# The top-k threshold search of a sparse-attention layer: per-tile small instructions with one SBUF tensor input

**Trace summary.** How to read it: one execution, slowest core, us unless ns; L and a number is a source line. 1 busy time by engine, 2 the same in 40 slices (tenths; PEclk the granted TensorE clock), 3 DMA queues, 4 the chain that set the end, 5 groups by cost and what they waited for, 6 DMA issues and landing times.

```text
span 3050.6 us, 46235 instructions; the slowest of 8 cores (3037.8 to 3050.6 us)
## 1 busy us (share of the span) xinstructions
PE 2225.7 (73%) x14573; PEld 1367.0 (45%) x14573; DVE 1736.8 (57%) x3131; ACT 1559.9 (51%) x2719; POOL 1090.3 (36%) x931
## 2 busy tenths in 40 slices
PE   1000749898989798886687979798989898883867
PEld 0000627464646373642435645555555453632525
DVE  1000083848696979889300445567787979899000
ACT  2212455556556565654454555555656554743542
POOL 0221045353535241442322535353435251422433
PEclk9999869898989899898797979898979898896988
DMA  6998516565545463543245655565544553531345
GB/s 179 309 315 287 171 49 208 184 203 186 188 161 192 145 187 118 174 137 104 90 138 178 209 194 188 192 196 185 195 158 164 179 170 122 190 111 69 125 152 200
DMA packets 141039, 526.45 MB, mean 173 GB/s; under 512 B 15361, under 2 KB 18433, under 8 KB 138754
## 3 DMA queue, kind: packets, MB, share of 16 engines
q1 hardware_dynamic: 134210, 498.86, 50.1%
q0 software_dynamic: 6592, 24.64, 2.0%
HBM read 480.45 MB, written 42.99 MB: 172 GB/s over the span
## 4 chain that ended last, share of the span: by engine, by line
PE 52%; DVE 15%; ACT 12%; DMA 10%; issue 6%; POOL 4%; SPq 0%; ACTq 0%; DVEq 0%; POOLq 0%
PE be L776 11%; DVE arena L1227 11%; PE be L789 10%; PE be L511 8%; DMA arena<-w_down 5%; PE be L754 3%; PE al L612 3%; PE be L574 2%; PE al L628 2%; PE al L609 2%; PE be L695 2%; DMA arena<-w_in 1%; ACT arena L955 1%; DMA arena<-x 1%; PE al L665 1%
## 5 line engine op out<-in xcount | busy, mean ns | idle before, releaser
L1227 DVE TENSOR_SCALAR_CACHE_REDUCE arena<-arena 128x384 int8<-128x384 f32 (+6 forms) x728 | 1045.5, 1473 | 1.1 <-issue 1.1
L1194 DVE SCALAR_TENSOR_TENSOR arena<-al,arena 128x512 f32<-128x512 f32 (+3 forms) x320 | 213.6, 670 | 671.6 <-ACT al L945 653.3
L776 PE MATMUL be<-arena 128*128 128x256 bf16 x4096 | 487.6, 276 | 10.6 <-ACT arena L1095 9.2
L789 PE MATMUL be<-arena 128*128 128x512 bf16 x2048 | 487.9, 386 | 5.9 <-DMA arena<-wblk 5.4
L955 ACT ACTIVATE arena<-al 128x1024 bf16<-128x1024 f32 x272 | 277.9, 1022 | 369.9 <-PE al L612 258.1
L776 PEld LDWEIGHTS be<-arena 128*128 128x128 bf16 x4096 | 395.2, 99 | 85.8 <-issue 31.8
L1409 POOL TENSOR_TENSOR arena<-arena 128x512 bf16<-128x512 f32 x256 | 266.0, 1042 | 439.7 <-ACT arena L1095 438.9
L789 PEld LDWEIGHTS be<-arena 128*128 128x128 bf16 x2048 | 203.6, 100 | 252.4 <-issue 26.6
L511 PE MATMUL be<-arena 128*128 128x256 bf16 x2048 | 267.0, 295 | 7.1 <-DMA arena<-wblk 5.7
L1095 ACT ACTIVATE arena<-be 128x512 f32<-128x512 f32 x256 | 152.8, 597 | 196.4 <-PE be L776 191.8
L521 PE MATMUL be<-arena 128*128 128x128 bf16 x256 | 29.6, 303 | 291.3 <-ACT arena L867 266.3
(11 more groups left out here) (180 smaller groups left out, 3326.5 us busy)
## 6 DMA issues: line engine op xcount, KB each, us to landing
arena<-wblk SPq DMA_DIRECT2D x752, 512.0 KB, 4.5
arena<-x SPq DMA_DIRECT2D x64, 512.0 KB, 4.5
arena<-w_up SPq DMA_DIRECT2D x8, 2048.0 KB, 36.3
arena<-w_down SPq DMA_DIRECT2D x8, 2048.0 KB, 37.3
out<-arena SPq DMA_DIRECT2D x32, 512.0 KB, 3.0
arena<-w_in SPq DMA_DIRECT2D x8, 1408.0 KB, 20.9
wblk<-arena POOLq DMA_DIRECT2D x20, 512.0 KB, 11.7
wblk<-arena POOLq DMA_DIRECT2D x8, 1024.0 KB, 17.6
```

Source lines behind the costliest of these rows:

```text
L776: mm = e.matmul(out=bb(k % 2)[:, f * 256:(f + 1) * 256], lhsT=wv[:, kc, f * 128:(f + 1) * 128], rhs=hnT[:, kc, :], start=(kc == 0), stop=( ...
L789: mm = e.matmul(out=bb(2 * a + nh), lhsT=aT[:, 4 * fg + f4, a * 128:(a + 1) * 128], rhs=w[:, f4, :], start=(fg == 0 and f4 == 0), stop=(fg ...
L1194: e.scalar_tensor_tensor(out=Sc, in0=ab(2 * (n % 2) + half)[:, 0:wd], scalar=wI[p % 2][:, a, h:h + 1], in1=pert[:, c:c + wd] if h == 0 els ...
L1227: e.tensor_scalar(out=junk8[:, a, 0:n], in0=S2[:, a, 0:n], scalar1=thr[:, a:a + 1], scalar2=None, op0=ALU.is_ge, op1=ALU.add, accum_out=cn ...
```

**Old kernel.**

| | before |
|---|---|
| time, median of 3 | 3056.25 us (3055.65 to 3059.08) |
| the profiled execution: time / span of its slowest core | 3052.18 us / 3050.6 us |
| busy share: PE, VectorE (DVE), ScalarE (ACT), GpSimd (POOL) | 73%, 57%, 51%, 36% |
| chain that ended last: PE / DVE / ACT / DMA / issue | 52% / 15% / 12% / 10% / 6% |
| of it the scan, L1227 | 11% |
| the chain's share of the scan, 1290 to 1500 us | 54.7% |
| the same, 2420 to 2640 us and 2640 to 2860 us | 45.9% and 52.1% |
| median duration of L1230, L1234, L1236 (from 160 to over 2300 ns) | 162, 161, 162 ns |

**Task.**

```python
def block(i):                                   # 128 queries
    dots = jnp.einsum("bthd,bsd->bths", qib, k_idx_f) * (IDX_DIM ** -0.5)
    score = jnp.einsum("bth,bths->bts", wb, jax.nn.relu(dots))
    score = jnp.where(causal[None], score, -jnp.inf)
    _, idx = lax.top_k(score, n_sel)            # n_sel = 256
    ...                                         # attention over the chosen keys alone
```

**Modification.** The three small instructions of a step, each on both tiles at once (128x2), become four, each on one tile (128x1): two that make `uw` from the count, and two that add `uw` and minus half the step width to the old `thr`. The three read two tensors from SBUF each; the four are `tensor_scalar` instructions with one tensor input, and take the rest as per-partition scalars. Minus half the step widths (`nhalf`) are made once in a search. A tile's next scan waits for its own `thr`, so the waits interleave the two tiles. `thp` is gone.

```diff
-    thr, thp, cnt, uw, tha, thf = sm(2), sm(2), sm(2), sm(2), sm(2), sm(2)
+    nhalf = sm(64).rearrange("p (a b) -> p a b", a=2)
+    thr, cnt, uw, tha, thf = sm(2), sm(2), sm(2), sm(2), sm(2)
...
-                e.memset(thr, 0.0).then_inc(v_th, 1)
+                e.memset(thr, 0.0).then_inc(v_thi, 1)
...
                 dve.wait_ge(v_w, 2 * (q + 1))
-                dve.wait_ge(v_th, q * (N_BIS + 1) + 1)
-                e.tensor_tensor(out=thp, in0=thr, in1=wtab[:, :, 1], op=ALU.subtract).then_inc(v_thp, 1)
+                e.tensor_scalar(out=nhalf, in0=wtab, scalar1=-0.5, scalar2=None, op0=ALU.mult).then_inc(v_thp, 1)
                 dve.wait_ge(v_T, 2 * (p + 1))
+                dve.wait_ge(v_thi, q + 1)
                 for k in range(N_BIS):
                     t = q * N_BIS + k
-                    dve.wait_ge(v_th, t + q + 1)
                     for a in range(2):
                         n = (i0 + a + 1) * 128
+                        dve.wait_ge(v_th, 2 * t - 1 + a)
                         e.tensor_scalar(out=junk8[:, a, 0:n], in0=S2[:, a, 0:n], scalar1=thr[:, a:a + 1], scalar2=None,
                                         op0=ALU.is_ge, op1=ALU.add, accum_out=cnt[:, a:a + 1]).then_inc(v_cnt, 1)
-                    dve.wait_ge(v_cnt, 2 * (t + 1))
-                    e.scalar_tensor_tensor(out=uw, in0=cnt, scalar=float(topk) - 0.5, in1=wtab[:, :, k], op0=ALU.is_ge,
-                                           op1=ALU.mult).then_inc(v_uw, 1)
-                    dve.wait_ge(v_uw, t + 1)
-                    dve.wait_ge(v_thp, t + q + 1)
-                    e.tensor_tensor(out=thr, in0=uw, in1=thp, op=ALU.add).then_inc(v_th, 1)
-                    dve.wait_ge(v_th, t + q + 2)
-                    e.tensor_tensor(out=thp, in0=thr, in1=wtab[:, :, k + 2], op=ALU.subtract).then_inc(v_thp, 1)
+                    for a in range(2):
+                        dve.wait_ge(v_cnt, 2 * t + a + 1)
+                        e.tensor_scalar(out=uw[:, a:a + 1], in0=cnt[:, a:a + 1], scalar1=float(topk) - 0.5,
+                                        scalar2=wtab[:, a, k:k + 1], op0=ALU.is_ge, op1=ALU.mult).then_inc(v_uw, 1)
+                    dve.wait_ge(v_thp, q + 1)
+                    for a in range(2):
+                        dve.wait_ge(v_uw, 2 * t + a + 1)
+                        e.tensor_scalar(out=thr[:, a:a + 1], in0=uw[:, a:a + 1], scalar1=nhalf[:, a, k:k + 1],
+                                        scalar2=thr[:, a:a + 1], op0=ALU.add, op1=ALU.add).then_inc(v_th, 1)
+                dve.wait_ge(v_th, 2 * (q + 1) * N_BIS)
```

More of the change, by code:

```diff
@@ L219, in build @@
     A_b = take(F32, [128, 8])
-    small = take(F32, [128, 400])
+    small = take(F32, [128, 464])
     sm_at = [0]
@@ L224, in sm @@
         sm_at[0] += n
-        assert sm_at[0] <= 400
+        assert sm_at[0] <= 464
         return small[:, sm_at[0] - n:sm_at[0]]
@@ L360, in build @@
     p_v, a_v, p_z, a_z = sem("p_v"), sem("a_v"), sem("p_z"), sem("a_z")
+    v_thi = sem("v_thi")
     p_idx, a_relu, v_S, v_max, v_T, v_w, v_cnt, v_uw, v_th, v_thp, v_tf, v_negm = (
```

**Predicted.** The prediction took most of the kernel as bound by TensorE, the search setting the end only around each sequence's last pairs. Savings of 17 us (first sequence) and 25 us (second, capped by TensorE's wait) made 42 us: 3014 us, range 2994 to 3037.

**After the run.** Faster: a run takes 0.91% less time than it did.

The kernel after takes 0.9909 of the time before, 95% interval 0.9885 to 0.9932: of 3056.25 us that is 28 us less (3026.45 us in the profiled execution).

The account below looks back on a forecast made before the run.

Parts of the forecast that it names:

- where the change acts: Around each sequence's last pairs: gain limited to about TensorE's two waits for the mask, 25.8 us at the longest, 51.5 in all.
- collisions with GpSimd: In a step's three two-input instructions: 0.53 us a step lost in a few long ones; one-input, single-column instructions should escape.
- the chain: From the accumulator's read to the next scan: 0.79 us becomes 0.55 to 0.65 with four alternating instructions, 0.15 to 0.25 less.
- the collisions in the searches that count: Delay of 0.53 us a step; together with the shorter dependent instructions about 0.7 us a step, 18 us per 26-step search.
- that two searches add up in the second sequence: Last two searches of sequence 2: 35 us would come, capped by TensorE's wait of about 25.7 us.
- The way to the other side: Strongest rival, in the steps: one-input instructions delayed too, about 4.5 us more a search, 13 over three, 3069 us; slower 0.06.

**Why the prediction was right in direction and too large.**

**The cause of the 28 us.** The last search of each sequence (26 bisection steps on VectorE, then the mask) became 13.7 us shorter (149.3 to 135.6 us and 149.0 to 135.25 us): its small instructions no longer wait for GpSimd, which had cost 10.2 us, and the chain between two scans is 4.4 us shorter. TensorE stands still for its mask that much less: 51.5 us of waiting became 23.9 us, 27.6 us less, and the time fell to 0.9909, 28 us. With the new instructions in these two searches alone, and the old ones in the twelve others, the kernel took 0.9922 of the time before and the wait was 23.0 us.

**Right: where the change acts.** The forecast bounded the gain by TensorE's two waits for the mask. Both waits shrank, neither vanished.

**Right: collisions with GpSimd.** The forecast took the long ones among the two-input instructions (162 ns in the median, up to 2.3 us) for collisions over SBUF, and expected none of them with one input on one column. Before, 165 lasted over 0.35 us, each began with a GpSimd instruction running, and each ended within 0.03 us of a GpSimd instruction's end; after, none of 1456 was over 0.28 us, though 469 began with a GpSimd instruction running. With a second SBUF tensor input put back on the single column, instructions of up to 2.4 us returned, 163 over 0.35 us, and the last searches took 145.1 and 142.75 us. The Trainium skill, "SBUF — State Buffer", section "SBUF: two separate sides", describes an exclusive lock that the instruction that starts first keeps to its end; the 165 all fit it.

**Right: the chain.** The estimate for four alternating instructions was 0.55 to 0.65 us from the count to the next scan, 0.79 before; 0.62 was measured, 26 times 0.17 us or 4.4 us a search. The forecast gave no sum for that estimate. The saving rests wholly on the interleaving: with the four instructions waiting for both tiles together, the step took 1.13 us, the last searches 148 us although no small instruction was long, and the kernel 0.9982 of the time before.

**Mis-sized: the collisions in the searches that count.** The forecast took the mean over all fourteen searches, 0.53 us a step, and so 18 us a search (17 where it summed). Collisions depend on what GpSimd does at the time, and in the two last searches they cost less: 8 long instructions each (11 in each search before them), 10.2 us above the median, 0.39 us a step. With the chain's 4.4 us that is 14.6 us, and 13.7 us was measured.

**Wrong: that two searches add up in the second sequence.** The chain of waits of the kernel before ran through the last two searches there, and the forecast took 35 us for them, cut by TensorE's wait to 25. The search before the last did become 18 us shorter (139.8 to 121.7 us), but then VectorE stood idle for 14.4 us until the scores of the last pair were there: in the kernel before, the first of them had been ready only 3.3 us before VectorE came to them. So the second sequence gave 13.7 us like the first, and the sum is 2 times 13.7, 27.4 us, not 42.

**The way to the other side.** The forecast's strongest rival was that one-input instructions are delayed as well. On two columns that is so: the same four instructions with one input on 128x2 took up to 2.46 us again, the last searches took 148.3 us, and the kernel 0.9986 of the time before. On one column it is not. The Trainium skill, "VectorE: DVE Perf Modes", section "Mode 2×_2P — use both read ports for one tensor", says that a one-input instruction on SBUF can take both read ports, each with one half of the tensor, split along its outermost non-unit dimension. A single column has no such dimension per partition; the runs agree with that reading, though no run shows the ports themselves.

**What to carry to other kernels.**

When small VectorE instructions in a loop have a short median and a long mean, lay them beside GpSimd's timeline: ends that coincide point to collisions, and here one tensor input with a single column, the rest as per-partition scalars, escaped them; one of the two alone did not. Count the collisions in the stretch that sets the end, not over the whole kernel, and give such instructions something independent to alternate with, or the waits for results take the gain back (0.49 us a step here). Where the chain runs through two stages in a row, look how far behind the next releaser is before adding both savings: here 14.4 of the 18 us that the first gave became idle time.

**What the runs showed of the hardware beyond that.**

- A value read as a per-partition scalar instead of as a second tensor costs about 0.055 us in these small instructions: the median of the same operation on 128x1 went from 158 to 213 ns, and that of the other, which has one per-partition scalar already, from 219 to 272 ns.
- A wait for the result of the instruction just before, on the same engine, is not free at this size: three such waits in a step cost 0.49 us (148.06 against 135.4 us for 26 steps), though every instruction has its semaphore in both kernels. The Trainium skill, "VectorE: DVE Perf Modes", section "The DRAIN you can't avoid", has eight copies take 13.88 us whether a semaphore follows each or only the last; for waits between dependent instructions of 0.2 to 0.3 us the measurement here decides otherwise.
- The chain of waits books a search of back-to-back instructions under "issue" (57.0% of the stretch from 1290 to 1500 us, against 6.5% with the same instructions and no interleaving), though it sets the end; the waits row of TensorE is the surer reading.
